# Attention scores and weighting in full fp32 on parts of the array, and the input squares moved from GpSimd to ScalarE and VectorE

**Profile.** One profiled execution on the slowest core, in us unless ns is written; L12 is line 12 of the kernel. 1 busy time (PEld: TensorE's weight loads), 2 busy tenths in 40 slices (PEclk: granted clock), 3 DMA queues, 4 the chain that ended last, 5 costly groups with the idle time before them and its releaser, 6 DMA issues.

```text
span 275.8 us, 4741 instructions; the slowest of 8 cores (271.7 to 275.8 us)
## 1 busy us (share of the span) xinstructions
PE 260.2 (94%) x2014; PEld 245.5 (89%) x2014; DVE 115.6 (42%) x209; ACT 72.9 (26%) x143; POOL 52.5 (19%) x55
## 2 busy tenths in 40 slices
PE   7899999969899999999999999999999999999980
PEld 6677769969899998999999999999999999998970
DVE  0689999743787576414613111111000000206156
ACT  4373115243554365442112111111000000003150
POOL 2699980200470000020240000000000000000003
PEclk9799999999999999999999999999999999999997
DMA  6998429999646364999999999999999994000002
GB/s 140 258 321 284 122 75 247 289 333 221 174 102 202 69 237 99 304 310 342 327 342 338 307 313 333 334 340 333 346 286 307 350 326 184 0 2 0 2 0 78
DMA packets 21813, 61.88 MB, mean 224 GB/s; under 512 B 4064, under 2 KB 6496, under 8 KB 21536
## 3 DMA queue, kind: packets, MB, share of 16 engines
q1 hardware_dynamic: 21504, 61.34, 71.9%
q10 hardware_dynamic: 288, 0.23, 0.2%
HBM read 60.30 MB, written 1.26 MB: 223 GB/s over the span
## 4 chain that ended last, share of the span: by engine, by line
PE 67%; DVE 19%; DMA 7%; ACT 3%; issue 2%; SPq 1%; DVEq 0%; ACTq 0%
PE ps L601 32%; PE ps L727 21%; DVE xs L925 5%; DMA x_raw<-x_t 4%; PE ps L415 4%; PE ps L417 3%; PE ps L416 3%; DMA w_raw<-w_stream 3%; DVE w_part L915 3%; DVE xs_s L932 2%; PE ps L517 2%; DVE rb L954 2%; PE ps L527 1%; DVE v_l L925 1%; DVE kk L915 1%
## 5 line engine op out<-in xcount | busy, mean ns | idle before, releaser
L601 PE MATMUL ps<-xg,w_raw 128*128 128x132 f32 x512 | 58.0, 276 | 0.4 <-DVE xg L921 0.4
L601 PEld LDWEIGHTS ps<-xg,w_raw 128*128 128x128 f32 x512 | 57.7, 190 | 0.6 <-DVE xg L921 0.6
L727 PE MATMUL ps<-hid,w_raw 128*128 128x132 f32 x512 | 57.8, 276 | 0.0
L727 PEld LDWEIGHTS ps<-hid,w_raw 128*128 128x128 f32 x512 | 57.7, 190 | 0.0
L1151 POOL TENSOR_TENSOR yg<-yg,rs 128x528 f32<-128x528 f32 (+1 forms) x3 | 3.8, 1270 | 141.9 <-DVE rs L1090 128.6
L415 PE MATMUL ps<-xs,w_part 128*128 128x336 f32 x64 | 21.0, 329 | 1.1 <-DVE w_part L915 1.1
L1124 DVE SCALAR_TENSOR_TENSOR hr<-ps,rf 128x264 f32<-128x264 f32 x16 | 6.7, 431 | 35.5 <-PE ps L601 35.3
L417 PE MATMUL ps<-xs,w_part 128*128 128x336 f32 x64 | 20.3, 317 | 0.0
L416 PE MATMUL ps<-xs,w_part 128*128 128x336 f32 x64 | 20.3, 316 | 0.0
L925 DVE SCALAR_TENSOR_TENSOR xs<-x_raw,vec,xs 128x692 fp32r<-128x692 f32 x8 | 15.8, 1973 | 10.3 <-ACT xs L747 10.3
L868 ACT ACTIVATE sq<-ps 128x396 f32<-128x396 f32 (+1 forms) x8 | 3.1, 392 | 60.8 <-PE ps L727 55.4
(11 more groups left out here) (134 smaller groups left out, 369.0 us busy)
## 6 DMA issues: line engine op xcount, KB each, us to landing
w_raw<-w_stream SPq DMA_DIRECT2D x97, 512.0 KB, 14.1
bias<-bias_p SPq DMA_DIRECT2D x8, 320.0 KB, 3.2
x_raw<-x_t SPq DMA_DIRECT2D x7, 346.0 KB, 10.9
kc<-cache_k SPq DMA_DIRECT2D x1, 1024.0 KB, 7.1
vc<-cache_v SPq DMA_DIRECT2D x1, 1024.0 KB, 10.7
xa<-x_t SPq DMA_DIRECT2D x1, 528.0 KB, 15.2
w_raw<-w_stream SPq DMA_DIRECT2D x2, 256.0 KB, 5.5
inv<-inv_n SPq DMA_DIRECT2D x1, 296.0 KB, 11.1
```

The costliest lines, as they stand in the source:

```text
L601: mm = pe.matmul(out, w[:, k, :], right(k), start=(first and k == ks[0]), stop=(last and k == ks[-1]), skip_group_check=shared)
L727: mm = pe.matmul(out_at(1, m), w[:, k, :], hid[:, f, :], start=(f == 0), stop=(f == FT - 1))
```

**Old kernel.**

| what | value |
|---|---|
| median of 3 runs | 277.91 us (276.85 to 278.4) |
| the profiled execution's own time | 277.61 us |
| its span (first to last instruction) on the slowest core, core 3 | 275.8 us |
| spans of the eight cores | 271.7 to 275.8 us |
| mean granted clock of TensorE, core 3 | 0.986 |
| VectorE busy | 115.6 us |
| PE time on the chain of waits | 67% |
| DMA busy share, 30 to 40 us / 50 to 70 us | 0.23 / 1.00 |

**Task.**

```python
h = rmsnorm(x, g_mix_pre)
qkvu = einsum("btd,de->bte", h, w_in)          # q, k, v: 8 heads x 64; u: 512 pooled channels
# prompt and sample, per head:
s = einsum(q, kb) * HEAD_DIM ** -0.5 + rel_bias[clipped distance]   # masked outside the band
attn = einsum(softmax(s), vb)
pool = (trailing means of u over 2/4/8/16 frames - u) @ w_pool * pool_scale
x = x + rmsnorm(concat[attn, pool] @ w_out, g_mix_post)
x = x + rmsnorm(square(relu(rmsnorm(x, g_ff_pre) @ w_ff1)) @ w_ff2, g_ff_post)
x = x + rmsnorm(sigmoid(x @ w_ple_gate) * (p @ w_ple), g_ple_post)
```

**Modification.**

- Scores: keys and queries are no longer split. Each pair's scores are four full-fp32 matmuls with 64 rows each, head a in the array's upper and head b in its lower rows (`scores(j)`), written to two areas of PSUM that share one bank, so the last of the four waits (`s_rest`) for the first. `kk`, `q_h`, `q_l`, their 16 copies and 16 subtractions for keys and 4 and 4 for queries are gone.
- Weighting: values and transposed probabilities are not split. `weigh(j)` is ten full-fp32 matmuls with 64 stationary columns, head a to PSUM partitions 0 to 63 and head b to 64 to 127. `v_l`, `pt_l`, the five subtractions for values and eight for probabilities are gone, and one copy instead of two puts a pair's result away.
- `kt` now holds the keys of all pairs, so the next pair's keys wait neither for the store of the last ones nor for GpSimd's copies of the sample's keys, which are gone.
- Input squares: ACT squares each k tile of x (8 instructions of 692 columns), VectorE adds them up (7). GpSimd only makes `xg_own`, in 8 pieces as x arrives.
- PSUM: the transposed probabilities move to banks 3 and 4, the pair's result to bank 5, pool maps to 6 and 7; the tail's order on PE, ACT and VectorE is written anew.

The diff, without declarations of buffers and semaphores:

```diff
@@ tensor
             def scores(j):
+                pe.wait_ge(k_t, 2 * j + 2)
+                if j == 0:
+                    pe.wait_ge(q_put, 2)
+                    pe.wait_ge(u_put, 1)
                 else:
-                    pe.wait_ge(s_max, h)
+                    pe.wait_ge(s_max, 2 * j)
...
-                for part in (q_h, q_l):
-                    for lo, hi in ((0, 512), (512, KEYS)):
-                        mm = pe.matmul(flat[:, lo:hi], part[:, h % 2, h // 2, OWN_S:OWN], kk[h][:, lo:hi], start=part is q_h, stop=part is q_l)
-                mm.then_inc(s_mm, 1)
+                for n, (e, lo, hi) in enumerate(((0, 512, KEYS), (1, P, KEYS), (0, 0, 512), (1, 0, P))):
+                    if n == 3:
+                        pe.wait_ge(s_rest, j + 1)
+                    mm = pe.matmul(flat[:, SCORES[e] + lo:SCORES[e] + hi], q_t[rows(e), j, OWN_S:OWN], kt[rows(e), j, lo:hi], start=True, stop=True)
...
             def weigh(j):
...
                 for i in range(KEY_TILES):
-                    th, tl = (t[:, i, :, :].rearrange("p e q -> p (e q)") for t in (pt_h, pt_l))
-                    mm = mm3(ps[:, 4, 0:2 * P], v_h[:, i, dims], v_l[:, i, dims], th, tl, i == 0, i == KEY_TILES - 1)
+                    for e in range(2):
+                        dims = slice(P * j + HEAD * e, P * j + HEAD * (e + 1))
+                        mm = pe.matmul(ps[rows(e), 5, 0:P], v_all[:, i, dims], pt[:, i, e, :], start=(i == 0), stop=(i == KEY_TILES - 1))
                 mm.then_inc(pv_mm, 1)
...
@@ scalar, in the loop over k
+                if k >= 2:
+                    act.wait_ge(ss_sum, k - 1)
+                act.activation((x_sqr[k % 2] if k else ss)[:, :], x_raw[:, k, :], ACT.Square).then_inc(x_sq if k else ss_sum, 1)
...
@@ vector, in the loop over k
+                if k:
+                    dve.wait_ge(x_sq, k)
+                    dve.wait_ge(ss_sum, k)
+                    add(ss[:, :], ss[:, :], x_sqr[k % 2][:, :]).then_inc(ss_sum, 1)
...
@@ vector, attention
                 if c == 0:
                     dve.wait_ge(k_mm, j + 1)
-                    if j:
-                        dve.wait_ge(k_out, 32 * j)
-                        dve.wait_ge(ks_put, j)
...
                 maxima(a)
+                maxima(b)
+                normalize(a)
                 keys_put(j + 1, 0)
-                normalize(a)
-                maxima(b)
-                keys_low(j + 1, 0)
                 normalize(b)
-                turned_low(a)
                 keys_put(j + 1, 1)
-                turned_low(b)
-                keys_low(j + 1, 1)
...
@@ gpsimd
             for k in range(KT):
                 pool.wait_ge(x_in[k], 16)
-                if k >= 2:
-                    pool.wait_ge(ss_sum, k - 1)
-                out = ss if k == 0 else x_sqr[k % 2]
-                mul(out[:, :], x_raw[:, k, :], x_raw[:, k, :]).then_inc(ss_sum if k == 0 else x_sq, 1)
-                if k:
-                    pool.wait_ge(x_sq, k)
-                    pool.wait_ge(ss_sum, k)
-                    add(ss[:, :], ss[:, :], x_sqr[k % 2][:, :]).then_inc(ss_sum, 1)
...
+                pool.tensor_scalar(xg_own[:, k, :], x_raw[:, k, 0:U_COLS], vec[:, G_PRE, k:k + 1], 1.0, ALU.mult, ALU.mult).then_inc(own_gained, 1)
```

More of the change, by code:

```diff
@@ L124, in build @@
     region("x_raw", OLD_X * SLOT)
-    region("late", 4 * (N_HEADS * ALL_KEYS + 2 * KEY_TILES * D_ATTN + 2 * D_ATTN + 4 * KEYS + 4 * KEYS))
-    region("keys", 4 * (ALL_KEYS + PAIRS * DEC))
-    region("q", 4 * (PAIRS * OWN * 5 + 160))
+    region("late", 4 * (FT * OWN + 2 * 2 * OWN + 8 * KT * OWN + 6 * OWN + 6 * OWN) + 512)
+    region("keys", 4 * PAIRS * ALL_KEYS)
+    region("q", 2 * XCB + 4 * (KEY_TILES + 1) * P)
     region("own", 4 * 2 * KT * OWN)
-    region("sample", 4 * (SKEYS + S_TILES * P))
+    region("sample", 4 * (SKEYS + S_TILES * P + PAIRS * DEC))
     region("norm", 2 * XCB)
@@ L166, in late @@
         return t
-    kk = [late(f"kk{h}", [ALL_KEYS], F32R) for h in range(N_HEADS)]
-    v_h = late("v_h", [KEY_TILES, D_ATTN], F32R)
-    v_l = late("v_l", [KEY_TILES, D_ATTN], F32R)
+    v_all = late("v_all", [KEY_TILES, D_ATTN])
     vs = late("vs", [D_ATTN])
@@ L173, in build @@
     bias = [late(f"bias{s}", [KEYS]) for s in range(2)]
-    v_new_t = at("v_new_t", [D_ATTN], ("late", o))
     prob = [late(f"prob{s}", [KEYS]) for s in range(2)]
     xg_own = at("xg_own", [KT, U_COLS], ("late", o))
-    pt_h = late("pt_h", [KEY_TILES, 2, P], F32R)
-    pt_l = late("pt_l", [KEY_TILES, 2, P], F32R)
-    kt = at("kt", [ALL_KEYS], ("keys", 0))
-    ks = at("ks", [PAIRS, DEC], ("keys", 4 * ALL_KEYS))
+    pt = late("pt", [KEY_TILES, 2, P])
+    kt = at("kt", [PAIRS, ALL_KEYS], ("keys", 0))
     x_sqr = [at(f"x_sqr{s}", [XC], ("q", s * XCB)) for s in range(2)]
@@ L858, in _ @@
             for e in range(2):
-                own = ps[rows(e), 1, 0:P].rearrange("p (j r) -> p j r", j=PAIRS)[:, :, OWN_S * e:OWN_S * (e + 1)]
+                own = ps[rows(e), 0, 0:P].rearrange("p (j r) -> p j r", j=PAIRS)[:, :, OWN_S * e:OWN_S * (e + 1)]
                 copy(mix[rows(e), 0:PAIRS, 0:OWN_S], own).then_inc(sample_put, 1)
@@ L994, in _ @@
                     .then_inc(q_put, 1)
-            for e in range(2):
-                for d in range(2):
-                    dve.wait_ge(q_high, 2 * e + d + 1)
-                    sub(q_l[rows(e if d == 0 else 1 - e), e, :, :], q_t[rows(e), :, :], q_h[rows(e), e, :, :]).then_inc(q_low, 1)
             split_keys(1)
```

202 lines of the change are left out of this document (83 added, 119 removed).

**Outcome.** The edit saved 2.7% of the run time.

The changed kernel took 270.45 us (median of four executions, 269.88 to 270.51) against 277.86 for the kernel before (four, 276.85 to 278.4): a ratio of 0.973, with a 95% interval of 0.970 to 0.976. The profiled execution took 270.44 us, against 277.61. Some executions of these kernels run in a slower state, with a lower granted clock on the cores of one die or both (299 us instead of 278 for the kernel before); no median or ratio in this text counts them. The forecast of 270.7 lies 0.3 us off, and the saving came as 7.2 us, where 6.9 was worked out. The sum came out better than its terms, though: one part was 1.0 us too large, and two were 0.6 and 0.7 too small.

The account below looks back on a forecast made before the run. TensorE, busy 94% of the span, was taken as the bound, held up by VectorE and late loads. Terms 1.7 + 3.4 + 0.2 + 2.1 - 0.5 = 6.9 us, from 277.61, gave 270.7 us, range 267.8 to 274.6.

Parts of the forecast that it names:

- The value stage: Value tiles on TensorE: with squares off GpSimd, VectorE no longer holds TensorE; 1.7 us less, bounds 1.0 to 1.9.
- core 3 is simply the core that paid most: Loads step: remark on the slowest core of the kernel before, beside the 3.4 us gain; the fastest span is 271.7.
- The loads: Cached keys, fourth query tile and pair-1 keys: earlier issue removes TensorE's waits of 2.34 and 1.09; 3.4 us less.
- Attention: Scores, weighting and borders of each pair: 3.14 us before, 2.6 after; 2.1 us less over four pairs.
- The borders: Entering and leaving half-array matmuls, four times a pair: 0 to 0.52 us, taken as 0.26.
- The wait for `pt_l`: Attention: TensorE's one wait for the low part of the split probabilities goes; 0.2 us less.
- The tail: After the pairs: ACT's copies for the sample end late and its scores wait for keys; 0.5 us more, bounds 0 to 1.2.
- (a): Rival, attention: borders and order of issue cost in full, attention gains nothing; 272.8 us, chance 0.18.
- (b): Rival, attention: everything overlaps and no border costs, 2.0 us more gained; 268.7 us, chance 0.14.
- (c): Rival, scores: the row halves run one after another, 3.7 us more; 274.4 us, chance 0.10.
- (d): Rival, loads: they stay late and the 3.4 us are not gained; 274.1 us, chance 0.08.
- (e): Rival, attention: neither row halves nor strips of 64 overlap, a pair costs 4.76 us; slower, 279.3 us, chance 0.05.

Follow-up runs that it names:

- e3_xg_own_late: Changed kernel, but GpSimd's last piece of `xg_own` waits for the root of the sum of squares, so cached keys are issued later: ratio 0.9874 to the kernel before.
- e5_scores_in_turn: Changed kernel, but the second head's score matmuls wait until the first head's are done: ratio 0.9936 to the kernel before.
- e6_weigh_whole: Changed kernel, but weighting is five whole-array matmuls of 256 columns, half of the result thrown away: ratio 0.9859 to the kernel before.
- e7_nothing_overlaps: Changed kernel with scores one head after the other and weighting on the whole array without strips: ratio 1.0068 to the kernel before.

**Why the prediction was right, and where it was not.**

**The value stage: 1.7 forecast, 2.18 on core 3, but 0.71 from slowest to slowest.** VectorE let go of TensorE as forecast. Its tile is 2.60 us against a forecast of 2.6; GpSimd's small pieces hold it little (its copies take 0.20 to 0.28); ACT's square costs 0.77 where 0.87 was taken. But the step said "core 3 is simply the core that paid most", and then took its gains as those of the kernel. That step failed. The stage in three parts, from the starts in TensorE's timeline:

| | before, core 3 | after, core 7 | after, core 3 |
|---|---|---|---|
| start to the rest of the first x | 7.09 | 8.28 | 7.45 |
| from there to the second k tile | 5.93 | 5.00 | 4.24 |
| second k tile to keys of pair 0 | 29.69 | 28.72 | 28.84 |

From slowest to slowest the work itself gained 0.93 + 0.97 = 1.90 us. Of that 1.19 went again, because the first x comes later on core 7. Core 7 had begun its keys latest before, too (43.83), and hid behind core 3's late loads.

The two terms inside were not sized right either. The held tiles gained 0.97 (0.85 on core 3) where 1.3 was forecast. I had put all of the last tile's 4.27 above 3.91 down to VectorE, and this tile still takes 42.00 - 37.81 = 4.19. The first tile gained 0.93, and 1.69 on core 3, where 0.4 was forecast. On core 3 part of this is luck, for its granted clock had fallen before and did not after, while falls are no rarer in the changed kernel (five cores in the profile before, three and five in the two after). Core 3's window in the kernel before:

```profile
9.00:11.00 2.00, 2.00 (x6) 1.43 (x5) 0.35 (x1) 0.86 (x2) 1.92 (x2) 0.50 0.96 295
```

The change also laid that fall bare. Before, cores that kept 1.00 from 4 to 14 us began the keys at 42.17 to 42.48, cores at 0.83 at 42.51 to 42.71, and only core 7, at 0.73, as late as 43.83: the later tiles of the first two groups ran at VectorE's 4.1. In the changed kernel cores at 1.00 begin them at 39.73 to 40.78, and cores at 0.83 at 41.12 to 42.00. A fall that had cost 0.2 us or so goes with a delay of about 1 now, and the prediction had no term for it.

**The loads: 3.4 forecast, 3.98 measured.** Cached keys at 32.12 (forecast 32.2), no DMA wait, keys of pair 1 at 63.91 (near 64.5). `e3_xg_own_late` shows that the issue is the cause. The size was off by 0.6 because I added up idle times in brackets (2.34 and 1.09). Such a bracket counts from the modelled end of the last matmul, while an undisturbed successor starts before that end: in the earlier trace rows 5.56 + 10.97 are 16.53 us of matmuls, and run without a break they take 15.99. Each break costs 0.27 beyond its bracket.

**Attention: 3.14 to 2.6 a pair forecast, and the terms held within 0.1.** Scores 1.28 (1.2), weighting 1.24 (1.15). The borders: the first product after the last keys comes 75.94 - 75.69 = 0.25 later, where keys follow each other at 0.15, and the second after the scores 78.72 - 78.46 = 0.26. So 0.1 at either end, 0.2 in all (0.26). Together 2.72 a pair. The same count in the kernel before, around, gives 84.97 - 82.13 - 0.31 = 2.53 for the weighting with one head's scores and 87.52 - 86.52 - 0.31 = 0.69 for the other's (0.31 is two steps of the keys), 3.22 in all, so 0.5 is saved in each of four pairs, 2.0, beside the 2.1 of the forecast. The first two of these starts in the kernel before, core 3:

```profile
82.13 0.32 PE L417 MATMUL ps<-xs,w_part 128*128 128x336 f32 x1
...
84.97 0.32 PE L416 MATMUL ps<-xs,w_part 128*128 128x336 f32 x1
```

`e5_scores_in_turn` and `e6_weigh_whole` show that both overlaps carry this term, with 5.5 and 3.6 us. Only the 0.1 of entering belongs to the halves, though. The 0.1 of leaving is the same after full fp32 on the whole array: behind the pool-input projection the second product of the keys comes 64.17 - 63.91 = 0.26 after the first.

**The wait for `pt_l`: 0.2 forecast.** It is gone. With what a break costs beside its bracket it was worth up to 0.45.

**The tail: -0.5 forecast, about 0 measured.** This step was wrong. I had ACT's copies of the sample's probabilities end 0.75 us after TensorE could use them. In the trace the weighting of the sample's values begins at 104.13 with no idle time, behind four matmuls of the output projection (eight passes), which leave off just as the two copies end, at 103.35 + 0.73. TensorE and ACT of core 3:

```profile
103.06 1.07 PE L606 MATMUL ps<-mix,w_raw 128*128 128x132 f32 x8
103.35 0.73 ACT L750 ACTIVATE pts<-ps 128x512 f32<-128x512 f32 x2
```

The 0.29 of the earlier trace rows went, and 0.26 came for the last keys, ahead of the sample's scores (0.1 forecast). By what is left, the tail costs nothing: attention and tail together gained 1.92 + 0.55 = 2.47, of which the pairs are 2.0 and the wait 0.2 to 0.45. I had forecast 1.8 for all of it.

In sum: 1.0 too much in the first term, 0.6 too little in the second and 0.7 too little in attention and tail. That 6.9 and 7.2 agree to 0.3 is owed to these cancelling.

**The rivals.** (a) would have put 0.52 a pair on the borders, and it is 0.2; scores in the order of issue would have cost 1.38, and they cost 1.28. The Trainium skill, "TensorEngine Tiling (Array Packing)", Tiling Modes, says that a change of tiling mode drains the engine. The rows agree with it for entering a half, at a price of 0.1 us, while the 0.1 of leaving comes without such a change, too, and the single matmul of 64 columns in the earlier trace rows costs nothing; what makes that difference is open. (b) had 2.12 a pair, and it is 2.72: the borders are 0.2, and scores and weighting lie 0.2 each above their columns. (c) is ruled out by 1.28 for two heads, (d) by the missing DMA waits, and (e) became the run `e7_nothing_overlaps`.

**What to carry to other kernels.**

Before an edit's gain is taken from the slowest core, look at each stage's time on every core: what is saved beyond the distance to the next core is not saved for the kernel, and that core may be late for another reason. Two half-sized matmuls in different halves of rows, or in different halves of columns, cost little more than one, if nothing stands between them; a single wait there cost 5.8 us, more than all that attention had gained. Taking one engine's wait away can also lay bare what the wait had hidden, as here a fall of the clock at the start. And an engine that looks harmless at 19% busy can set the pace of its neighbour: what VectorE's 64-column copy takes tells at once whether GpSimd is in its way.

**What the runs showed of the hardware that I had not expected.**

- Two matmuls of 64 rows each, in full fp32, take 1.28 us for two heads of 640 columns, and 2.68 one after another. Two strips of 64 columns take 1.24, and the same work over the whole array 2.25.
- Entering half-array matmuls from whole-array ones costs 0.1 us (starts 0.25 apart instead of 0.15), and entering full-fp32 matmuls on the whole array costs nothing (0.15). Going back from full fp32 to the keys costs 0.1 us from either (0.26 between the first two products).
- A copy of 0.20 us took 1.22 and an addition of 0.87 took 2.01, each ending only after the GpSimd instruction that it fell under; GpSimd work that nobody reads cost the kernel 11.8 us.
- One idle time of 0.85 and one of 1.74 us in TensorE's first 8 us were followed by a granted clock of 0.50 for some 3 us, which cost 1.0 us. With 0.21 and 0.96 us (core 3) it stayed at 1.00, but so it did with 0.82 and 1.43 us on core 6. Three extra products of 128 columns (two ahead, one within the first tile) kept it at 1.00 on all cores of the profiled execution.
